# Three fp32 blocks on one core: the third block's two attentions woven into its weight tiles

## The diff under test

The third block's weight tiles come in another order, and `weave` runs one generator of all its tiles (`tiles3`) with one of everything else (`pe_side3`, `act_side3`, `dve_side3`). Both branches' attention is one list of 16 steps, in which scores run two steps ahead and values one step behind. Head norms are split over ScalarE (square) and VectorE (sums for both token tiles at once), the gate is folded into the reciprocal of the softmax sum, and the buffers are laid out anew. The bias row is written to DRAM 128 times, with a row pitch of 385 floats, and read with a pitch of 384, so the mirrored rows and the reversal go. Its small matmul (`pe_bias`) moves into the middle of the third feed-forward.

```diff
-    s += seq_tm("t1", 8, 512, 512) + seq_tm("t2", 8, 512, 512) + seq_tm("t3", 8, 512, 512)
-    s += seq_fm("cf", 8, 512, 256) + seq_tm("t4", 8, 512, 512)
-    s += seq_tm("c1k", 16, 256, 256) + seq_tm("t5", 8, 512, 512) + seq_tm("c1v", 16, 256, 256)
-    s += seq_fm("gb", 8, P, P) + seq_tm("za", 8, 512, 512) + seq_tm("zb", 8, 512, 512)
-    s += seq_tm("gm", 8, 2048, 512)
-    s += seq_tm("ba", 4, D, 512) + seq_tm("bb", 4, D, 512) + seq_tm("o3", 8, D, D)
+    for name in ("t1", "t2", "t4", "t5", "t3"):
+        s += seq_tm(name, 8, 512, 512)
+    s += seq_fm("gb", 8, P, P) + seq_fm("cf", 8, 512, 256)
+    s += seq_tm("c1k", 16, 256, 256) + seq_tm("c1v", 16, 256, 256) + seq_tm("za", 8, 512, 512)
+    s += seq_tm("gma", 8, D, 512) + seq_tm("ba", 4, D, 512) + seq_tm("zb", 8, 512, 512)
+    s += seq_tm("gmb", 8, D, 512) + seq_tm("bb", 4, D, 512) + seq_tm("o3", 8, D, D)
...
+        ATT = [(tt, g0 + h0) for g0, nh in ((0, 8), (8, 16), (24, 8)) for tt in range(2) for h0 in range(0, nh, 4)]
...
+        def pe_att(T_):
+            pe_att_scores(T_, 0)
+            pe_att_scores(T_, 1)
+            yield
+            for i in range(NA + 1):
+                if i:
+                    pe_att_values(T_, i - 1)
+                if i < NA:
+                    pe_att_turn(T_, i)
+                if i + 2 < NA:
+                    pe_att_scores(T_, i + 2)
+                yield
...
+        def dve_att(V):
+            dve_att_scores(V, 0)
+            dve_att_scores(V, 1)
+            yield
+            for i in range(NA + 1):
+                if i:
+                    dve_att_values(V, i - 1)
+                if i < NA:
+                    dve_att_share(V, i)
+                    ev_att_turn(V, i)
+                if i + 2 < NA:
+                    dve_att_scores(V, i + 2)
+                yield
...
+        def dve_att_scores(V, i):
...
+            for q in range(2):
...
+                V.e.scalar_tensor_tensor(ss[:, q:q + 3:2, 0:n],
+                                         ps[at][:, :].rearrange("p (h k) -> p h k", h=2)[:, :, 0:n], 0.125, bias,
+                                         ALU.mult, ALU.add).then_inc(*V.up("ev", at))
+            V.own()
+            V.e.tensor_reduce(m_[:, :], ss[:, :, 0:n], AX.X, ALU.max).then_inc(*V.up())
...
-            pe_heads(T_, "aq", part(aQt), 4, [("t1", "n", 1)])
-            pe_rev(T_)
-            pe_heads(T_, "ak", part(aKt), 4, [("t2", "n", 1)])
-            pe_moba(T_)
-            meet(T_, "moba")
...
-            pe_cmp(T_)
-            meet(T_, "nsa")
-            pe_sel(T_)
...
+            weave(tiles3(T_), pe_side3(T_))
...
-            pe_ffn(T_, "f3", HB, [("f3u", "f3d")], 22, x_of(4), 2)
-            pe_bias(T_)
+            pe_ffn(T_, "f3", HB, [("f3u", "f3d")], 22, x_of(4), 2, pe_bias)
...
-            small_load(G, "scr", d["scr"].rearrange("(h n) -> h n", h=16), dr[:, :])
+            src = dr[:, 0:384].unsqueeze(1).to_broadcast([16, P, 384])
+            small_load(G, "scr", bass.AP(d["scr"].tensor, 0, [[P * 385, 16], [385, P], [1, 384]]), src)
...
-                src = bass.AP(d["scr"].tensor, P - tt * P, [[1, P], [512, 16], [1, n]])
+                src = bass.AP(d["scr"].tensor, T - 1 - tt * P, [[384, P], [P * 385, 16], [1, n]])
                 small_load(G, f"bi{tt}", BI[:, :, tt * P:tt * P + n], src)
```

More of the change, by code:

```diff
@@ L218, in constants @@
     c["base"] = np.concatenate([np.eye(P), p[:, None] <= p[None, :], p[:, None] > p[None, :],
-                                np.tile(p, (P, 1)), ones, np.eye(P)[::-1]], 1)
+                                np.tile(p, (P, 1)), ones], 1)
     c["mneg4"] = np.tile(np.where(p[:, None] <= p[None, :], 0.0, NEG), (1, 4))
@@ L459, in program @@
         epst = sb(top, "eps", [P, 2])
-        ident, triu, tril, iota, onesc, rev = [cb[:, j * P:(j + 1) * P] for j in range(6)]
+        ident, triu, tril, iota, onesc = [cb[:, j * P:(j + 1) * P] for j in range(5)]
         psW = [ctx.enter_context(nc.psum_tensor(f"pw{i}", [P, 512], F32)) for i in range(4)]
@@ L616, in program @@
         HI += sbs(MORE_HIS, c, "hix", [P, SLOT], F32R)
+        c = top.again()
+        c2 = c.again()
+        XX = sbs(2, c2, "XX", [P, 2, T])
+        aKt = sb(c, "Kt", [P, 2, 512])
+        bQt = sb(c, "Qt", [P, 2, 512])
+        KD = sb(c.again(), "KD", [P, 2, 4, 2, 64])
+        ZB = sb(c.again(), "ZB", [P, 2, 512])
         c = moe.again()
@@ new lines, in program @@
+        GMA, GMB = sbs(2, c.again(), "GM", [P, 2, D])
+        aQ = sb(c, "aQ", [P, 4, T])
+        aK = sb(c, "aK", [P, 4, T])
+        aV = sb(c, "aV", [P, 2, 512])
+        aQt = sb(c, "Qt", [P, 2, 512])
+        KV = sb(c, "KV", [P, 2, 512])
+        YHb = sb(c.again(), "YH", [P, 4, T], F32R)
+        bQ = sb(c, "bQ", [P, 4, T])
+        YLb = sb(c.again(), "YL", [P, 4, T], F32R)
+        bK = sb(c, "bK", [P, 4, T])
+        c2 = c.again()
+        YHa, YLa = sb(c2, "YH", [P, 4, T], F32R), sb(c2, "YL", [P, 4, T], F32R)
@@ L958, in x_of, with pe_ffn @@
             return [turned_half(("x", j), 1)]
-        def pe_ffn(T_, key, hb, blocks, nf, ready, lag):
+        def pe_ffn(T_, key, hb, blocks, nf, ready, lag, aside=None):
             n = nf * len(blocks)
             for i in range(n + 1):
+                if aside and i == nf // 2:
+                    aside(T_)
                 if i < n:
@@ L998, in pe_ffn, with ev_ffn @@
                 T_.also(key, "down", g0 + 1)
-        def ev_ffn(L, key, hb, blocks, nf, lag, final):
+        def ev_ffn(L, key, hb, blocks, nf, lag, final, aside=None):
             n = nf * len(blocks)
             for i in range(n + 1):
+                if aside and i == nf // 2:
+                    aside(L)
                 if i < n:
@@ L2296, in dve_norm3, with act_squares3, dve_sums3 @@
             dve_turn(V, ("x", 7), 8, XH, XL)
-        def dve_head_norm(V, name, src, n):
+        def act_squares3(A, name, src, n):
+            A.wait_ge("ev", (name, 0, 1, 0))
+            A.own()
+            A.e.activation(SQ[:, :, 0:n * 64], src[:, :, 0:n * 64], ACT.Square).then_inc(*A.up(name, "sq"))
+        def dve_sums3(V, name, n):
+            V.wait_ge(name, "sq")
+            for tt in range(2):
+                V.e.tensor_reduce(rs[:, 32 + n * tt:32 + n * (tt + 1)],
+                                  SQ[:, tt, 0:n * 64].rearrange("p (h e) -> p h e", h=n), AX.X, ALU.add).then_inc(*V.up())
+            V.also(name, "ss")
@@ L2304, in dve_head_norm @@
[L2304 to L2322, removed]
+                r = rs[:, 32 + n * tt:32 + n * (tt + 1)].unsqueeze(2).to_broadcast([P, n, 64])
+                for o in dst(tt):
+                    V.e.tensor_tensor(o, v, r, ALU.mult).then_inc(*V.up())
@@ L2324, in part, with in_place, twice @@
+            V.also(name, "n")
+        def in_place(src):
+            return lambda tt: [src[:, tt, :].rearrange("p (h e) -> p h e", h=8)]
+        def twice(tt):
+            return [KD[:, tt, :, j, :] for j in range(2)]
         def part(src):
             return lambda tt, f: src[:, tt, f * P:f * P + P]
[L2327 to L2347, removed]
@@ L2349, in ev_moba, with kd_part, att_keys, att_count @@
-        def ev_moba(L):
-            run(ev_soft(L, "moba", 8, 64, S_a, b_rel(0), lambda tt, h: YA[:, tt, h * 64:(h + 4) * 64], causal))
+        def kd_part(tt, f):
+            return KD[:, tt, f, :, :].rearrange("p a e -> p (a e)")
+        ATT = [(tt, g0 + h0) for g0, nh in ((0, 8), (8, 16), (24, 8)) for tt in range(2) for h0 in range(0, nh, 4)]
+        NA = len(ATT)
+        def att_keys(i):
+            tt, g0 = ATT[i]
+            return 15 if g0 >= 24 else P * (tt + 1)
+        def att_count(i):
+            return sum(4 // per_bank(att_keys(k))[1] for k in range(i))
@@ new lines, in pe_att_scores @@
+        def pe_att_scores(T_, i):
+            tt, g0 = ATT[i]
+            n = att_keys(i)
+            if i == 0:
+                T_.wait_ge("ev", ("aq", 2))
+                T_.wait_ge("ev", ("ak", 2))
+            if i == 4:
+                T_.wait_ge("ev", ("bq", 2))
+                T_.wait_ge("ev", ("bk", 2))
+            if i == 12:
+                T_.wait_ge("ev", ("kcT",))
+            tq = slice(tt * P, tt * P + P)
+            for q in range(2):
+                b = W.take(T_, ("att", "s", i, q))
+                for j in range(2):
+                    h = g0 + q + 2 * j
+                    r, f = rows_of(h), h % 8 // 2
+                    if g0 < 8:
+                        x, k = aQ[r, f, tq], aK[r, f, 0:n]
+                    elif g0 < 24:
+                        x, k = bQ[r, f, tq], bK[r, (h - 8) // 4, 0:n]
+                    else:
+                        at = 15 * ((h - 24) // 4)
+                        x, k = bQ[r, f, tq], KC[r, at:at + 15]
+                    e = T_.e.matmul(b[:, j * 256:j * 256 + n], x, k, start=True, stop=True)
+                e.then_inc(*T_.up("att", "s", i, q))
@@ new lines, in pe_att_turn @@
+        def pe_att_turn(T_, i):
+            nkt, per, kn = per_bank(att_keys(i))
```

(414 more changed lines are left out.)

253 lines of the change are left out of this document (54 added, 199 removed).

## The program it belongs to

```python
h = rms_norm(x); proj = h @ w_in        # split into q_a,k_a,v_a,z_a,q_b,kc,vc,ksl,vsl,kwn,vwn,gate_b,z_b,gate_m
o_a = moba(norm(q_a), norm(k_a), v_a, bias_a)           # 8 heads of 64; at 256 tokens: causal attention + bias table
k_cmp = norm(gelu(windows(kc) @ w1k) @ w2k)             # 15 windows of 32 tokens, 2 groups; v_cmp likewise
o_b = g0*attn(q_b, k_cmp, v_cmp) + g1*attn(q_b, ksl, vsl, bias_b) + g2*attn(q_b, kwn, vwn, bias_b)
y_a, y_b = o_a * silu(z_a), o_b * silu(z_b)
x = x + (sigmoid(gm_a) * (y_a @ w_branch_a) + sigmoid(gm_b) * (y_b @ w_branch_b)) @ w_out
```

## Baseline

| | |
|---|---|
| median of 3 runs | 2981.14 us (2978.1 to 2986.63) |
| the profiled execution: time, span | 2986.65 us, 2984.9 us |
| busy PE / DVE / ACT | 2721.5 / 1970.3 / 1527.4 us (91 / 66 / 51% of the span) |
| mean granted TensorE clock | 0.933 |
| DMA | 629.23 MB, mean 211 GB/s |

### Its profile

The page is one execution under the profiler, slowest core; times in us unless marked ns, Lnnn a source line. Parts: engine busy times, 40 slices in busy tenths (PEclk is TensorE's granted clock), DMA queues, the critical chain, the costliest instruction groups (busy, mean ns, idle before and its releaser), DMA issues.

```text
span 2984.9 us, 34507 instructions
## 1 busy us (share of the span) xinstructions
PE 2721.5 (91%) x14831; PEld 2347.5 (79%) x14831; DVE 1970.3 (66%) x1942; ACT 1527.4 (51%) x1606; POOL 16.1 (1%) x31
## 2 busy tenths in 40 slices
PE   7999897998998998998878999999999999768698
PEld 6988776887897976998767888888888888657576
DVE  4556578454555655555547898898988989655554
ACT  3436334333443353443536777777777777434442
POOL 0000000000000000000000000000000000000000
PEclk9999987899999998999878999999999999979689
DMA  5545232343455534554227999999999999643122
GB/s 226 189 157 187 99 124 85 130 171 122 156 185 179 189 141 142 184 185 160 105 80 292 347 359 340 346 358 348 359 343 343 359 348 359 231 140 109 70 90 94
DMA packets 87904, 629.23 MB, mean 211 GB/s; under 512 B 9792, under 2 KB 9808, under 8 KB 12736
## 3 DMA queue, kind: packets, MB, share of 16 engines
q1 hardware_dynamic: 84352, 609.92, 55.5%
q0 software_dynamic: 3392, 17.04, 1.7%
HBM read 625.83 MB, written 1.08 MB: 210 GB/s over the span
## 4 chain that ended last, share of the span: by engine, by line
PE 83%; DVE 10%; ACT 5%; issue 1%; DMA 1%; ACTq 0%; DVEq 0%; SPq 0%; POOLq 0%
PE pw L701 14%; PE pw L703 14%; PE pw L702 14%; PE py L701 11%; PE py L702 11%; PE py L703 11%; DVE lo L686 3%; ACT hi L683 2%; PE py L1084 2%; PE pw L2181 1%; DVE st L883 1%; DVE X L895 1%; DVE X L890 1%; PE pw L823 1%; ACT SS L1117 1%
## 5 line engine op out<-in xcount | busy, mean ns | idle before, releaser
L686 DVE TENSOR_TENSOR lo<-raw,hi 128x2048 fp32r<-128x2048 f32 x414 | 942.9, 2279 | 550.9 <-ACT hi L683 550.9
L683 ACT ACTIVATE hi<-raw 128x2048 fp32r<-128x2048 f32 x414 | 786.2, 1901 | 436.7 <-PE py L703 337.8
L701 PE MATMUL pw<-XH,hi 128*128 128x256 f32 x1688 | 487.2, 289 | 27.0 <-DVE XL L861 12.6
L702 PE MATMUL pw<-XL,hi 128*128 128x256 f32 x1688 | 485.0, 287 | 0.0
L703 PE MATMUL pw<-XH,lo 128*128 128x256 f32 x1688 | 484.7, 287 | 0.0
L686 DVE TENSOR_TENSOR lo<-raw,hix 128x2048 fp32r<-128x2048 f32 x168 | 384.9, 2292 | 53.5 <-ACT hix L683 49.9
L701 PEld LDWEIGHTS pw<-XH,hi 128*128 128x128 f32 x1688 | 332.1, 197 | 31.6 <-DVE lo L686 11.9
L702 PE MATMUL pw<-lo,GH 128*128 128x512 f32 x896 | 354.2, 395 | 0.0
L683 ACT ACTIVATE hix<-raw 128x2048 fp32r<-128x2048 f32 x168 | 321.7, 1916 | 39.1 <-PE py L703 37.5
L702 PEld LDWEIGHTS pw<-XL,hi 128*128 128x128 f32 x1688 | 332.2, 197 | 1.2
L703 PEld LDWEIGHTS pw<-XH,lo 128*128 128x128 f32 x1688 | 331.6, 196 | 0.0
(11 more groups left out here) (506 smaller groups left out, 3940.9 us busy)
## 6 DMA issues: line engine op xcount, KB each, us to landing
raw<-in_wts SPq DMA_DIRECT2D x577, 1024.0 KB, 4.8
GB<-in_rows POOLq DMA_DIRECT2D x8, 1024.0 KB, 5.0
BI<-scratch_bias POOLq DMA_DIRECT2D x1, 2048.0 KB, 16.0
raw<-in_wts SPq DMA_DIRECT2D x3, 512.0 KB, 3.3
raw<-in_wts SPq DMA_DIRECT2D x2, 576.0 KB, 3.4
X<-in_x SPq DMA_DIRECT2D x1, 1024.0 KB, 5.1
nrow<-in_rows POOLq DMA_DIRECT2D x2, 512.0 KB, 4.0
O<-in_mem POOLq DMA_DIRECT2D x1, 1024.0 KB, 5.3
```

The costliest lines, as they stand in the source:

```text
L683: L.e.activation(hi, raw, ACT.Copy).then_inc(*L.up("hi", n))
L686: L.e.tensor_tensor(lo, raw, f32(hi), ALU.subtract).then_inc(*L.up("lo", n))
L701: T_.e.matmul(o, x[0], w[0], start=first, stop=False)
L702: T_.e.matmul(o, x[0], w[1], start=False, stop=False)
```

## Forecast, written ahead of the run

TensorE was taken to bound the third block, with serial attention stretches between weight tiles. Terms 184, 63, 10 and 20 us made 277 instead of 340, about 63 saved: 2918 us, range 2893 to 2946.

## On the chip

New time over old: 0.9917, so faster.

| kernel | median us | ratio to before, 95% interval | third block, us |
|---|---|---|---|
| before | 2983.89 | | 348.4 |
| changed | 2958.37 | 0.9917 [0.9896, 0.9938] | 324.1 |

Before and changed are medians of four runs each. "Third block" is read from one trace of each kernel, from ScalarE's first copy of the turned input (2631.31 us before, 2626.16 after) to the last residual addition (2979.69 and 2950.21 us). The block gave 24.3 us.

A forecast was written before the change was run, and what follows sets the result against it.

The forecast's parts named there:

- attention products: Third block: some 390 small attention matmuls, estimated at 0.16 us each when the clock is up, 63 us in all.
- softmax waits covered by tile work: Third block: all attention work alternates with weight tiles, so tile work covers softmax waits; 277 us instead of 340.
- weight tiles 184: Third block: 624 matmuls at 0.222 us, 139 us; four further tiles add 21, half-width ones 24; 184 us of 340.
- small products 10: Third block: turns and the small products add 10 us to the sum.
- 20 for VectorE falling behind: Third block: 20 us allowed for VectorE falling behind in steps with half-size tiles and for the tail.
- The clock: Third block: with attention alternating with weight tiles, the granted clock should stay up; before, 0.50 and 0.56 from 2800 to 2840 us.
- Reversal and bias write: Reversal matmuls, 12.0 us on the chain, go; the larger bias write should be hidden in the feed-forward before the third block.
- The other side: 18 attention steps: VectorE work makes TensorE wait 4 us each, small matmuls keep pace; 72 us return, about 2990 us; slower 0.03.

## Looking back

### Why the prediction was right in its direction and wrong in its size

**Main cause.** Weaving attention between weight tiles put three engines' program orders into two closed loops, and these took back some 35 of the about 59 us that the block could have gained. With ScalarE's exponentials moved one step later, and the results of three tiles put into other PSUM banks, the third block took 287.0 us instead of 324.1, and the kernel 2925.9 us instead of 2958.4, with the same busy time of VectorE (82.1 us against 82.4) and ScalarE (70.3 in both) in the slow stage, from 2686 to 2842 us of the changed kernel. The block's first tile, which no edit touches, took 2.2 us less in one of these two traces by a higher granted clock (0.91 against 0.65); without it the first edit alone gave 17.8 us, the second alone 7.2, both 34.9. So much of what had been forecast was there to be had, if partly for another reason (see the attention products).

**The step that failed: softmax waits covered by tile work, with 20 us for stalls and the tail.** The prediction expected 277 us where 340 were spent, from weight tiles 184, attention products 63, small products 10, and 20 for VectorE falling behind. Over the same piece the changed kernel took some 316 us, since the block went from 348.4 to 324.1 us. With the attention products at what they really cost, below, some 80 us remain where 20 were allowed. The prediction had asked how much work VectorE gets in a step (some 6 us). That was the wrong question: in the slow stage VectorE was busy 53% and ScalarE 45% of the time. What mattered is who stands ahead of whom in each engine's order. ScalarE made a step's exponentials before the split of the next weight tile; the exponentials wait for VectorE's maxima, and VectorE's next work waits for the split. So the times of the two engines added up: rounds of 12.4 and 11.5 us in this stage, where a step that TensorE led took 8.85 us further on. The two engines worked at the same time for 17.8 of the 156 us, and for 45.2 of 138.5 with the exponentials one step later. Leaving out the maxima shortened the block by 10.2 us while the loop stood, and by 2.7 us once it was cut (both without the first tile).

The Trainium skill says, in Perfetto Trace Analysis, in the section Optimizing Scalar/DVE Operations, that if these engines are not saturated but cause bubbles elsewhere, breaking up instructions may let work finish sooner. The trace agrees with its diagnosis (53% and 45% busy, TensorE idle 40 of 156 us); here the cure was another order of the same instructions.

**The second loop was not in the prediction at all.** Three tiles shared a ring of PSUM banks with the attention. By the engines' program orders such a tile waited for the copy that empties the bank, the copy stood behind exponentials on ScalarE, and they behind the eviction and split that wait for the tile before. TensorE's visible waits were only 10.8 us, but moving the three results was worth 17.0 us of the block once the first loop was cut, and ScalarE's and VectorE's waits to copy two of them fell from 15.1 and 15.0 us to 2.9 and 2.6.

The Trainium skill, Perfetto Trace Analysis, Optimizing Tensor Performance under Matmuls, has independent groups of matmuls rotate through different PSUM banks so that emptying one overlaps the next. In this trace rotation was not enough: the changed kernel did rotate through four banks, and TensorE still waited 10.8 us, as the emptying stood behind other work. With these three results in the other ring, no wait before those tiles is left.

**The clock.** It was expected to stay up. In the slow stage its mean was 0.81, a mix of its two levels (1.2 and 2.4 GHz), with TensorE idle 40.1 of 156 us; with both loops cut it was 0.93, with 18.0 of 121 us idle; in the 48 us behind the slow stage, where TensorE was never idle, it was 1.00. Some 670 matmuls kept TensorE busy 115.9 us in the one kernel and 103.0 in the other. So of the stage's 35 us, 22 were idle time and 13 slower matmuls.

**Attention products: too dear.** 63 us were allowed for some 390 small matmuls, 0.16 us each. At full clock a step's 16 value products took 1.73 us, its 8 turns 0.88 and 8 scores 0.56: 3.17 us for 32, about 0.10 us each, or some 40 us in all (the larger scores take more). This error of some 20 us ran the other way and hid a part of the stalls: even with both loops cut some 40 us of stalls, slow clock and tail are left where 20 were allowed, so that the 287.0 us come near the forecast for the block (348.4 less 63) partly by luck.

**Reversal and bias write: right in kind, worth less.** The reversal left the chain with its 12.0 us; put into the kernel before alone, the bias part shortened the block by 9.4 us (7.1 without the first tile) and the kernel by 6.4. The larger write in the feed-forward was hidden for the most part, but not wholly: from one norm's statistics to the next norm's took 203.9 us before and 205.5 after.

**The other side**, a stall of 4 us in each of 18 steps: stalls of about that size did come, but only in one stage, where TensorE stood idle eleven times, 40 us in all and not 72, so the kernel was still faster.

### What to carry to other kernels

When work of several engines is woven, write down for each engine what it waits for and what stands behind that wait in its order, and look for a closed round; its length is a sum over engines, whatever their busy shares. In the profile the sign is two engines, neither of them full, that seldom work at the same time (17.8 of 156 us here), and a wait that vanishes when one of them does its part a step later (53.5 to 4.3 us). A long wait alone is no sign: VectorE waited 46.1 us for high parts even with both loops cut. Give the consumer a step of slack, and where the main stream and the woven one share a ring of buffers, look at what stands ahead of the copy that empties a buffer.

### What the runs showed of the hardware

The bias write, 3072 KB from 16 partitions in runs of 1536 bytes, took 36.1 us to land (87 GB/s by these numbers), while weight tiles kept landing in a median of 4.8 us. The feed-forward around it took 205.3 to 206.7 us in the seven kernels with this write and 203.9 without it; which part of the 1.4 to 2.8 us is the write's and which the small product's beside it stays open. Small fp32 matmuls of 64 and 128 columns followed each other every 0.11 us at full clock, although the profile lists 0.27 to 0.31 us for one, as they overlap: start-to-start times on the chain are the better price.
